# Expert gate and up weights in column groups of 1024, 1024, 1024 and 512 instead of seven of 512

### What is the reference?

```python
def _swiglu(h, wg, wu, wd):
    return (jax.nn.silu(h @ wg) * (h @ wu)) @ wd

def _moe(h, w_router, b_router, wg, wu, wd):
    ...
    logits = (t @ w_router).astype(jnp.float32) + b_router
    top_v, top_i = lax.top_k(logits, TOP_K)
    top_w = jax.nn.softmax(top_v, -1)
    gates = jnp.sum(jax.nn.one_hot(top_i, N_EXPERTS, dtype=jnp.float32) * top_w[..., None], axis=1)
    out = jnp.zeros_like(t)
    for e in range(N_EXPERTS):
        out = out + gates[:, e:e + 1].astype(t.dtype) * _swiglu(t, wg[e], wu[e], wd[e])
```

### What was edited?

Gate and up are now worked in four groups per expert, of 1024, 1024, 1024 and 512 columns. A chunk of a wide group holds 256 rows by 1024 columns, so that a row of it is 4 KB instead of 2 KB; four gate chunks, four up chunks and then the down chunks of the group before follow each other. PE alternates between the two PSUM banks of a wide group within a chunk. The two silus of a wide group come after its last gate chunk, the two products after its last up chunk; the two transposes of the hidden columns come after the next group's first and third chunk. Buffers of the hidden columns go by the place of a half in its group, and the small work between the groups is put at other places. Down chunks, and the number of chunks and of matmuls, stay as they are.

```diff
+MOE_GROUPS = ((0, 1), (2, 3), (4, 5), (6,))
+
+
+def moe_group(m):
+
+    return m // 4, MOE_GROUPS[m % 4]
+
+
 def u_moe(wg, wu, wd):
 
     out = []
-    for n in range(7 * NEXP + 1):
-        x, b = n // 7, n % 7
+    for m in range(4 * NEXP + 1):
+        x, bs = moe_group(m)
         if x < NEXP:
-            out += u_blk(wg[x], 512 * b, 512 * b + 512, f"moe{x}g") + u_blk(wu[x], 512 * b, 512 * b + 512, f"moe{x}u")
-        if n > 0:
-            x, b = (n - 1) // 7, (n - 1) % 7
-            out += u_tm(wd[x], 4 * b, 4 * b + 4, f"moe{x}d")
+            n0, n1 = 512 * bs[0], 512 * bs[-1] + 512
+            out += u_blk(wg[x], n0, n1, f"moe{x}g", 4 // len(bs)) + u_blk(wu[x], n0, n1, f"moe{x}u", 4 // len(bs))
+        if m > 0:
+            x, bs = moe_group(m - 1)
+            out += u_tm(wd[x], 4 * bs[0], 4 * bs[-1] + 4, f"moe{x}d")
...
-    PIECES = {(4, "u"): 0, (5, "g"): 1, (5, "u"): 2, (6, "g"): 3}
-    SCATTERS = {(2, "g"): 0, (2, "u"): 1, (3, "g"): 2, (3, "u"): 3}
+    PIECES = {(5, "g"): 0, (4, "u"): 1, (5, "u"): 2, (6, "g"): 3}
+    SCATTERS = {(3, "g"): 0, (2, "u"): 1, (3, "u"): 2, (4, "g"): 3}
+
+    def place(n):
+        return n % 7 % 2
+
+    def earlier(n):
+
+        return n - (2 if n % 7 > 1 else 1 if n % 7 == 0 else 3)
+
+    def halves_before(m):
+        x, bs = moe_group(m - 1)
+        return [7 * x + b for b in bs]
...
-        for n in range(7 * NEXP + 1):
-            x, b = n // 7, n % 7
+        for m in range(4 * NEXP + 1):
+            x, bs = moe_group(m)
+            before_ = halves_before(m) if m else ()
             for q, nm in ((0, "g"), (1, "u")) if x < NEXP else ():
-                bk = 2 * q + n % 2
-                for k in range(2):
-                    i = CH[f"moe{x}{nm}"][2 * b + k]
+                for k in range(2 * len(bs)):
+                    i = CH[f"moe{x}{nm}"][2 * bs[0] + k]
                     t.wait_ge(*lo(i))
-                    if b == 0 and q == 0:
-                        t.wait_ge(*gathered(x, k))
-                    if k == 0 and n > 1:
-                        t.wait_ge(*(dve_moe("hid", n - 2) if q else act_moe("silu", n - 2)))
-                    for c in range(4):
-                        kc = 4 * k + c
-                        z = mm3(t, PS[:, bk, :], GH[:, x % 2, kc, :], GL[:, x % 2, kc, :], hi_of(i)[:, c, :],
-                                lo_of(i)[:, c, :], kc == 0, kc == 7)
+                    if bs[0] == 0 and q == 0 and k % 2 == 0:
+                        t.wait_ge(*gathered(x, k // 2))
+                    if k == 0 and m > 0:
+                        t.wait_ge(*(dve_moe("hid", before_[-1]) if q else act_moe("silu", before_[-1])))
+                    deep = 4 // len(bs)
+                    for c in range(deep):
+                        kc = deep * k + c
+                        for nb in range(len(bs)):
+                            z = mm3(t, PS[:, 2 * q + nb, :], GH[:, x % 2, kc, :], GL[:, x % 2, kc, :],
+                                    hi_of(i)[:, c, 512 * nb:512 * nb + 512], lo_of(i)[:, c, 512 * nb:512 * nb + 512],
+                                    kc == 0, kc == 7)
                     z.then_inc(*used.up(i))
-                    if q == 0 and n > 0 and k == (n == 1):
-                        pe_turn_hidden(t, n - 1)
-                pe_between(t, x, b, nm)
-            if n > 0:
-                pe_down(t, n - 1)
+                    if m > 0 and (q, k) == (0, 0):
+                        pe_turn_hidden(t, before_[0])
+                    if len(before_) == 2 and (q, k) == ((0, 2) if len(bs) == 2 else (1, 0)):
+                        pe_turn_hidden(t, before_[1])
+                    if k % 2:
+                        pe_between(t, x, bs[k // 2], nm)
+            for n in before_:
+                pe_down(t, n)
...
+    def act_silu_moe(a, x, b):
+        n = 7 * x + b
+        a.wait_ge(*used(CH[f"moe{x}g"][2 * MOE_GROUPS[b // 2][-1] + 1]))
+        if earlier(n) >= 0:
+            a.wait_ge(*dve_moe("hid", earlier(n)))
+        a.activation(SGm[:, place(n), :], PS[:, place(n), :], ACT.Silu).then_inc(*act_moe.up("silu", n))
+        if n == 1:
+            act_scaled_bias(a)
+        if 7 < n < 38:
+            act_small(a, n - 8)
...
     def act_moe_program(a):
         act_router(a)
@@ -2336,32 +2374,27 @@
         act_early_out(a, 0)
         act_gather(a, 0, 1)
         split_hi(a)
-        for n in range(7 * NEXP + 1):
-            x, b = n // 7, n % 7
-            if x < NEXP:
+        for m in range(4 * NEXP + 1):
+            x, bs = moe_group(m)
+            before_ = halves_before(m) if m else ()
+            for q, nm in ((0, "g"), (1, "u")) if x < NEXP else ():
+                for k in range(2 * len(bs)):
+                    split_hi(a)
+                    if m > 0 and (q, k) == (0, 0):
+                        act_hidden_moe(a, before_[0])
+                    if len(before_) == 2 and (q, k) == ((0, 2) if len(bs) == 2 else (1, 0)):
+                        act_hidden_moe(a, before_[1])
+                    if x > 0 and bs[0] == 2 and (q, k) == (0, 0):
+                        act_y(a, x - 1)
+                    if q == 0 and k == 2 * len(bs) - 1:
+                        for b in bs:
+                            act_silu_moe(a, x, b)
+                    if k % 2:
+                        act_between(a, x, bs[k // 2], nm)
+            for n in before_ if x < NEXP else ():
                 split_hi(a)
-            if 0 < n < 56:
-                act_hidden_moe(a, n - 1)
-            if x < NEXP:
-                split_hi(a)
-                if x > 0 and b == 1:
-                    act_y(a, x - 1)
-                a.wait_ge(*used(CH[f"moe{x}g"][2 * b + 1]))
-                if n > 1:
-                    a.wait_ge(*dve_moe("hid", n - 2))
-                a.activation(SGm[:, n % 2, :], PS[:, n % 2, :], ACT.Silu).then_inc(*act_moe.up("silu", n))
-                act_between(a, x, b, "g")
-                if n == 1:
-                    act_scaled_bias(a)
-                if 7 < n < 38:
-                    act_small(a, n - 8)
-                split_hi(a)
-                split_hi(a)
-                act_between(a, x, b, "u")
-            if n == 55:
-                act_hidden_moe(a, 55)
-            if 0 < n < 56:
-                split_hi(a)
+                if n == 53:
+                    act_hidden_moe(a, 55)
...
+    def dve_product_moe(v, x, b):
+        n = 7 * x + b
+        v.wait_ge(*act_moe("silu", n))
+        v.wait_ge(*used(CH[f"moe{x}u"][2 * MOE_GROUPS[b // 2][-1] + 1]))
+        if earlier(n) >= 0:
+            v.wait_ge(*pe_moe("hid", earlier(n)))
+        v.tensor_tensor(HFm[:, place(n), :], SGm[:, place(n), :], PS[:, 2 + place(n), :], ALU.mult).then_inc(
+            *dve_moe.up("hid", n))
+        if n == 0:
...
+            x, bs = moe_group(m)
+            before_ = halves_before(m) if m else ()
+            for q, nm in ((0, "g"), (1, "u")) if x < NEXP else ():
+                for k in range(2 * len(bs)):
+                    split_lo(v)
+                    if m > 0 and (q, k) == (0, 0):
+                        dve_hidden_moe(v, before_[0])
+                    if len(before_) == 2 and (q, k) == ((0, 2) if len(bs) == 2 else (1, 0)):
+                        dve_hidden_moe(v, before_[1])
+                    if x > 0 and bs[0] == 2 and (q, k) == (0, 1):
+                        dve_y_lo(v, x - 1)
+                    if q == 1 and k == 2 * len(bs) - 1:
+                        for b in bs:
+                            dve_product_moe(v, x, b)
+                    if k % 2:
+                        dve_between(v, x, bs[k // 2], nm)
+            for n in before_ if x < NEXP else ():
                 split_lo(v)
-            if 0 < n < 56:
-                dve_hidden_moe(v, n - 1)
-            if x < NEXP:
+                if n == 53:
+                    dve_hidden_moe(v, 55)
                 split_lo(v)
-                dve_between(v, x, b, "g")
-                split_lo(v)
-                if x > 0 and b == 1:
-                    dve_y_lo(v, x - 1)
-                if n < 55:
-                    split_lo(v)
-                v.wait_ge(*act_moe("silu", n))
-                v.wait_ge(*used(CH[f"moe{x}u"][2 * b + 1]))
-                if n > 1:
-                    v.wait_ge(*pe_moe("hid", n - 2))
-                v.tensor_tensor(HFm[:, n % 2, :], SGm[:, n % 2, :], PS[:, 2 + n % 2, :], ALU.mult).then_inc(
-                    *dve_moe.up("hid", n))
-                if n == 0:
-                    dve_gates(v)
-                if n in (1, 2):
-                    dve_scaled_gain(v, n - 1)
-                if n in (3, 4):
-                    dve_scaled_bias(v, n - 3)
-                dve_between(v, x, b, "u")
-                if 39 < n < 48:
-                    dve_fold(v, n - 40)
-            if n == 55:
-                split_lo(v)
-                dve_hidden_moe(v, 55)
-            if 0 < n < 56:
-                split_lo(v)
-                split_lo(v)
-                if b == 0:
```

(43 more changed lines are left out.)

### What does the profiler show before the change?

The page is one execution under the profiler, slowest core; times in us unless marked ns, Lnnn a source line. Parts: engine busy times, 40 slices in busy tenths (PEclk is TensorE's granted clock), DMA queues, the critical chain, the costliest instruction groups (busy, mean ns, idle before and its releaser), DMA issues.

```text
span 2624.3 us, 37646 instructions
## 1 busy us (share of the span) xinstructions
PE 2575.9 (98%) x15545; PEld 2296.0 (87%) x15545; DVE 2189.4 (83%) x2487; ACT 1541.5 (59%) x1626; POOL 47.8 (2%) x84
## 2 busy tenths in 40 slices
PE   7999999999999999999999999999999999999998
PEld 6889988888888888888888899999999999998998
DVE  6988877799989899999989889985577799864877
ACT  3534345577777777777777756544554566344544
POOL 1010000000000000000000000000000000000000
PEclk9999999999999999999999999999999999999999
DMA  9669955399999999999999954443555534554553
GB/s 328 227 246 367 356 207 179 123 371 372 355 376 358 360 357 376 355 355 369 357 355 364 335 188 145 149 169 135 196 192 183 183 122 137 166 179 153 177 189 109
DMA packets 376496, 670.44 MB, mean 255 GB/s; under 512 B 27129, under 2 KB 199935, under 8 KB 371455
## 3 DMA queue, kind: packets, MB, share of 16 engines
q1 hardware_dynamic: 358336, 662.02, 71.5%
q10 hardware_dynamic: 17983, 5.94, 0.9%
HBM read 663.72 MB, written 4.19 MB: 255 GB/s over the span
## 4 chain that ended last, share of the span: by engine, by line
PE 85%; DVE 7%; DMA 2%; ACT 2%; issue 2%; POOL 0%; ACTq 0%; SPq 0%; DVEq 0%; POOLq 0%
PE PS L464 24%; PE PS L466 24%; PE PS L465 24%; DVE LO L459 3%; PE PS L572 2%; PE PS L2846 2%; PE PS L1758 1%; ACT HI L438 1%; DMA RAW<-in_w_ada_dram 1%; DMA AR<-in_w_ada_dram 1%; PE PS L782 1%; DMA RAW<-in_w_in_dram 1%; PE PS L2734 1%; PE PS L2725 1%; PE PS L2910 1%
## 5 line engine op out<-in xcount | busy, mean ns | idle before, releaser
L459 DVE TENSOR_TENSOR LO<-RAW,HI 128x2048 fp32r<-128x2048 f32 (+1 forms) x407 | 922.4, 2273 | 148.8 <-ACT HI L438 147.2
L438 ACT ACTIVATE HI<-RAW 128x2048 fp32r<-128x2048 f32 x410 | 780.6, 1904 | 330.3 <-PE PS L466 288.4
L464 PE MATMUL PS<-X1H,HI 128*128 128x256 f32 (+1 forms) x2128 | 608.3, 286 | 5.4 <-DVE X1L L656 4.7
L465 PE MATMUL PS<-X1L,HI 128*128 128x256 f32 (+1 forms) x2128 | 603.9, 284 | 0.0
L466 PE MATMUL PS<-X1H,LO 128*128 128x256 f32 (+1 forms) x2128 | 603.7, 284 | 0.0
L464 PE MATMUL PS<-HI,X1H 128*128 128x512 f32 x1056 | 419.1, 397 | 4.0 <-DVE LO L459 2.6
L464 PEld LDWEIGHTS PS<-X1H,HI 128*128 128x128 f32 (+1 forms) x2128 | 408.4, 192 | 9.7 <-issue 5.7
L466 PE MATMUL PS<-HI,X1L 128*128 128x512 f32 x1056 | 412.1, 390 | 0.0
L465 PE MATMUL PS<-LO,X1H 128*128 128x512 f32 x1056 | 411.4, 390 | 0.0
L465 PEld LDWEIGHTS PS<-X1L,HI 128*128 128x128 f32 (+1 forms) x2128 | 408.6, 192 | 1.6
L466 PEld LDWEIGHTS PS<-X1H,LO 128*128 128x128 f32 (+1 forms) x2128 | 408.4, 192 | 0.5
(11 more groups left out here) (419 smaller groups left out, 2808.2 us busy)
## 6 DMA issues: line engine op xcount, KB each, us to landing
RAW<-in_w_in_dram SPq DMA_DIRECT2D x66, 1024.0 KB, 5.5
RAW<-in_expert_w_gate_dram SPq DMA_DIRECT2D x66, 1024.0 KB, 7.0
RAW<-in_expert_w_up_dram SPq DMA_DIRECT2D x65, 1024.0 KB, 7.1
RAW<-in_expert_w_down_dram SPq DMA_DIRECT2D x61, 1024.0 KB, 6.9
RAW<-in_ffn_w_up_dram SPq DMA_DIRECT2D x55, 1024.0 KB, 6.0
AR<-in_expert_w_down_dram SPq DMA_DIRECT2D x51, 1024.0 KB, 7.5
AR<-in_expert_w_up_dram SPq DMA_DIRECT2D x47, 1024.0 KB, 6.7
AR<-in_expert_w_gate_dram SPq DMA_DIRECT2D x46, 1024.0 KB, 7.2
```

What stands on the lines that cost most here:

```text
L438: a.activation(HI[:, n % NH, 0:size(i)], raw_at(i), ACT.Copy).then_inc(*hi.up(i))
L459: v.tensor_tensor(LO[:, m % NH, 0:n], raw_at(i), HI[:, m % NH, 0:n].bitcast(F32), ALU.subtract).then_inc(*lo.up(i))
L464: t.matmul(o, lh, rh, start=first, stop=False)
L465: t.matmul(o, lh, rl, start=False, stop=False)
```

### How long did it take before?

| what | value |
|---|---|
| median of 3 runs | 2627.12 us |
| the three runs | 2627.07, 2627.12, 2630.57 us |
| span of the profiled execution | 2624.3 us (its own time is not listed apart from the three runs) |
| busy in the whole span: PE, PE weight load, VectorE, ScalarE | 98%, 87%, 83%, 59% |
| 700 to 1400 us: busy PE, VectorE, ScalarE | 697.65, 638.93, 516.91 of 700 us |
| 700 to 1400 us: granted TensorE clock; DMA share; bandwidth | 1.00; 1.00; 361 GB/s |
| gate and up chunks, issue to landing (median, whole span) | 6.7 to 7.2 us for 1 MB |

### What did the forecast say?

TensorE was taken to set the pace, busy 697.65 of 700 us. Rows 0, matmuls 0, gather stalls +6, second transpose +2 and old stalls -4 sum to +4 us, giving 2631 us, range 2621 to 2644.

### Faster or slower?

Run time went up by 0.74%.

The changed kernel takes 2646.84 us (median of 4 runs, 2644.89 to 2649.14), against 2628.85 us for the kernel before in the same comparison: a ratio of 1.0074, 95% interval 1.0062 to 1.0085. It is slower by some 18 us.

What follows compares the result with a forecast made beforehand.

Steps and rivals of the forecast that it cites:

- within 0.2%: Whole kernel: the case that its time stays within 0.2% of the kernel before, given a chance of 0.48.
- TensorE sets the pace and nobody waits for a weight transfer, so longer rows are worth 0 us: Weight loads, 700 to 1400 us: 4 KB rows shorten transfers that no engine waits for, 0 us.
- The matmuls are the same, 0 us on PE itself: PE's matmuls: number, shape and operands stay, only order and PSUM banks change, 0 us.
- What moves is the small work between the splits: Between splits: paired silus and products fit plain groups; where gather pieces follow, 1 us stall, twice in three experts, 6 us.
- The second transpose of hidden columns waits for the low half of the first, some tenths per expert, 2 us: Hidden-column transposes: the second, tied to the low half of the first, loses some tenths per expert, 2 us.
- Old stalls go, -4 us: PE's waits for VectorE's low halves: some old stalls, spread over other places, go, -4 us.
- The way to the faster side: All experts: the new order removes all old low-half stalls, 10 us, giving 2617 us; chance of faster 0.15.

### Why was the prediction wrong?

The forecast was 2631 us, in a range of 2621 to 2644 us, with "within 0.2%" the likeliest; 2646.84 us were measured, a ratio of 1.0074 (1.0062 to 1.0085).

The main cause of the loss is the order of VectorE's work. A wide group makes its two products in one go, and the side jobs that the code ties to a product (gates, residual gains and biases of 1.22 us each, folds of up to 1.8 us) came to stand close together between two low-half splits, so that PE ran dry. In expert 0 it stood 1.91 us behind a product, a gain, a product and a bias in a row, and 2.39 us where one bias stood between two products, a gather piece followed, and ScalarE had waited 4.15 us for that bias before it could go on splitting. Besides, the products of the first and of the last group of all stood behind one split too many, and PE waited 2.27 and 2.03 us for them. With only the side jobs spread out again, and the wide groups kept, the kernel took 2638.11 us, a ratio of 1.0045 instead of 1.0074; with the products of the first and the last group also moved ahead of one split it took 2632.76 us, 1.0024. So about two thirds of the loss, by these ratios, are VectorE's order of work, and the length of the rows shows no part in it.

- "TensorE sets the pace and nobody waits for a weight transfer, so longer rows are worth 0 us": right about the time. The changed kernel with its rows cut back to 2 KB took 2646.23 us, the same. That the longer rows shorten the transfers is not shown: gate and up chunks took 6.6 to 7.2 us from issue to landing in the changed kernel, 6.7 to 7.2 before.
- "The matmuls are the same, 0 us on PE itself": right for the work and its rate at full clock: in experts 1 to 7 the matmuls of 128x512 start 227 ns apart in the median in both kernels. It left out what a stall does to the clock: behind each of three waits of 1.91 to 2.39 us in expert 0 the matmuls started 0.43 us apart instead of 0.23, which cost 1.6 to 1.7 us more each time. That is luck in part: with the rows cut back to 2 KB three waits as long brought one slow stretch, not three, and with the side jobs spread a wait of 2.3 us brought none. The Trainium skill ("TensorE: Matmul & The Clock Gate", section "What's actually happening") says of the start of a kernel that the count of slow matmuls differs from run to run of the same code. Behind waits something like it is seen here, between kernels with the same waits of PE.
- "What moves is the small work between the splits": the right kind of cause, but too small and only in part in the right place. This is the step that failed. It charged 6 us to the gather pieces of three experts and nothing to the gates, gains, biases and folds, though the diff shows them behind the product, which now runs twice in a row. In expert 0, where the gates, gains and biases are, the changed kernel's profiled run lost 10.7 us; with these jobs and the folds spread out it lost 2.5 us there. In the 580 us from 700 on, which hold the gather pieces of two experts and nowhere two side jobs in one gap, PE was idle for 1.7 us against 1.2 before, so the pieces by themselves cost some 0.5 us in two experts, not 4. In expert 0 PE did stall at a gather piece, for 2.39 us, but with a bias in the same gap and ScalarE held up by it; with the bias moved and the piece left in its place that stall was gone. The slack was read from 700 to 1400 us, and the first expert, which does other work, lies ahead of that stretch.
- The same term left out the first and the last group of all. There the next transposes wait for a product that stands behind one more split, and the first group has no down chunks of an earlier one to cover it: 2.3 and 2.0 us of PE waiting. Both waits are gone with the products moved.
- "The second transpose of hidden columns waits for the low half of the first, some tenths per expert, 2 us": borne out in kind. The weight load waited for it seven times in experts 1 to 7, 3.4 us in all, and the matmul itself 0.6 us once. With the folds spread these experts still take 2.1 to 2.2 us more than before; that these waits make up that sum was not tested by itself.
- "Old stalls go, -4 us": they did not. From 700 to 1400 us PE and its weight load waited 9.9 us for low halves, 7.4 us before. There was also less to gain than that: before, PE itself was idle for only 2.35 of these 700 us, or 3.3 us over the 980 us of all experts, and the rest of the 7.4 us are waits of the weight load that PE did not stand for. The way to the faster side, a gain of 10 us, rested on the same reading.

Left open: with the side jobs spread and the first and last products moved, the kernel is still 5.8 us over the one before. Its profiled run is 2.1 us over it in experts 1 to 7 and 3.2 us behind the experts, where PE stands 2.47 us without a visible cause ahead of 60 matmuls that are on the chain that ended last. How much of the stall of 2.39 us came from the work in the gap, and how much from ScalarE's wait for the bias, was not tried apart. Bunching the same side jobs in the kernel before, with its narrow groups, starved PE for 2.2 us in the trace but gave a ratio of only 1.0008 (0.9999 to 1.0017); so what one bunch costs is read from traces and from the gain of spreading, not from that run's time.

### What carries over to other kernels?

When work is regrouped, list everything that the code hangs on the regrouped step, and add up per gap what an in-order engine now does between two deliveries to the bottleneck: here 3.5 us in one gap starved PE for 1.91 us, and with the same jobs one to a gap no wait of PE there was over 0.7 us. Ask as well which other engine waits for a job that now comes later: a bias held ScalarE up for 4.15 us. Read the slack in the stretch where the extra jobs are (the first and the last round), not in the steady middle. A wait of the matmul engine of about 2 us cost another 1.6 to 1.7 us at the lower clock behind it in some runs, and nothing in others.

### What did the runs show of the hardware that was not expected?

- In the changed kernel waits of PE of 2.27, 1.91 and 2.39 us, with PE busy without a break for 10 us and more ahead of each, were followed by some 3.4 to 3.8 us of matmuls 0.43 us apart; behind the first of them the lower clock began only 1.4 us after PE had gone on. With the rows cut back to 2 KB waits of 2.27 and 1.90 us were not followed by it and one of 2.39 us was; with the side jobs spread a wait of 2.3 us was not, nor was one of 2.2 us in the kernel before with its side jobs bunched. The ten runs of the kernel with the side jobs spread and the first and last products moved go from 2629.82 to 2638.82 us; the two longest have a mean clock of 0.994, the others 0.996 to 0.998. Where the long ones lose it is not shown.
- An unexplained wait of PE of 2.17 to 2.49 us, put down to issue, at the same instruction (PE's last scatter of the last expert) in all four kernels with wide groups and in neither of the two with narrow ones. Behind the waits of 2.47 and 2.49 us matmuls ran at the lower clock, behind those of 2.17 and 2.41 us they did not.
